# Recurrence scores on one core: one 128-column product for each block, its crossing quadrant written over by a 64-by-64 product

## What was changed

The keys with exp(-b) now stand in one piece (`KD`, 2048 columns of `ringscr`), written by one DVE instruction instead of two, and the ending keys of the first chunks apart (`KC`, 1024 columns). For each block TensorE makes one product of the block's 128 keys with its 128 queries, which gives three quadrants as wanted and a wrong crossing quadrant, and then one product of the 64 ending keys with the 64 queries of the second chunk, into partitions 0 to 63 and the last 64 of the block's columns, over the wrong quadrant. The count of products stays at four for each head.

```diff
-        KM = ringscr[:, 1024:4096].rearrange("p (b s c) -> p b s c", s=3, c=CHUNK)
-        def keys_even(h, t):
-            return ringscr[:, 1024 + (TT * h + t) * 192:1024 + (TT * h + t) * 192 + P]
-        def keys_odd(h, t):
-            return ringscr[:, 1088 + (TT * h + t) * 192:1088 + (TT * h + t) * 192 + P]
+        KD = ringscr[:, SLOT:2 * SLOT]
+        KC = ringscr[:, 1024:2048]
+        def crossing_keys(h, t):
+            return KC[:, (TT * h + t) * CHUNK:(TT * h + t + 1) * CHUNK]
...
                     for t in range(TT):
-                        for n, keys in ((2 * t, keys_even), (2 * t + 1, keys_odd)):
-                            c = slice(n * CHUNK, (n + 1) * CHUNK)
-                            pe.matmul(bank[:, c], keys(h, t), head(QD, h)[:, c], start=True, stop=True)
+                        c = slice(t * P, (t + 1) * P)
+                        pe.matmul(bank[:, c], head(KD, h)[:, c], head(QD, h)[:, c], start=True, stop=True)
+                        c = slice(t * P + CHUNK, (t + 1) * P)
+                        pe.matmul(bank[0:CHUNK, c], crossing_keys(h, t), head(QD, h)[:, c], start=True, stop=True)
...
-                    for s in range(2):
-                        ins = dve.tensor_tensor(KM[:, :, 2 * s, :], pairs_of[:, :, s, :], t5[:, :, s, :], ALU.mult)
-                    ins.then_inc(g_seq, 1)
+                    dve.tensor_tensor(KD, rflat[:, 1, :], T5, ALU.mult).then_inc(g_seq, 1)
```

More of the change, by code:

```diff
@@ L1552, in beside_i @@
                     dve.wait_ge(g_seq, 12)
-                    pairs_of = rflat[:, 1, :].rearrange("p (b s c) -> p b s c", s=2, c=CHUNK)
-                    t5 = T5.rearrange("p (b s c) -> p b s c", s=2, c=CHUNK)
-                    for s in range(2):
-                        ins = dve.tensor_tensor(KM[:, :, 2 * s, :], pairs_of[:, :, s, :], t5[:, :, s, :], ALU.mult)
-                    ins.then_inc(g_seq, 1)
+                    dve.tensor_tensor(KD, rflat[:, 1, :], T5, ALU.mult).then_inc(g_seq, 1)
                     b4 = B.rearrange("p (n c) -> p n c", c=CHUNK)
@@ L1565, in beside_i @@
                     kt, t5, qt = chunks(rflat[:, 1, :]), chunks(T5), chunks(QD)
-                    dve.tensor_tensor(KM[:, :, 1, :], rflat[:, 1, :].rearrange("p (b s c) -> p b s c", s=2, c=CHUNK)[:, :, 0, :],
+                    dve.tensor_tensor(KC.rearrange("p (b c) -> p b c", c=CHUNK), rflat[:, 1, :].rearrange("p (b s c) -> p b s c", s=2, c=CHUNK)[:, :, 0, :],
                                       T5.rearrange("p (b s c) -> p b s c", s=2, c=CHUNK)[:, :, 0, :], ALU.mult).then_inc(g_seq, 1)
@@ L1571, in beside_i @@
                     dve.wait_ge(g_seq, 16)
-                    dve.tensor_tensor(kt[:, :, 0, :], KM.rearrange("p (h t) s c -> p h t s c", t=TT)[:, :, 0, 1, :],
+                    dve.tensor_tensor(kt[:, :, 0, :], KC.rearrange("p (h t c) -> p h t c", t=TT, c=CHUNK)[:, :, 0, :],
                                       decay[:, :, 1:2].broadcast_to([P, HH, CHUNK]), ALU.mult).then_inc(g_seq, 1)
```

## The computation

```
b = jnp.cumsum(logf, axis=-2)            # within a chunk of 64 tokens
q_dec = q * jnp.exp(b)
k_dec = k * jnp.exp(-b)
k_end = k * jnp.exp(b_last - b)
attn = jnp.einsum('bhnck,bhnsk->bhncs', q_dec, k_dec)
attn = jnp.where(mask, attn, 0.0)
o_intra = jnp.einsum('bhncs,bhnsv->bhncv', attn, v)
S = dc[..., None] * S + k_end^T v        # carried from chunk to chunk; o_inter = q_dec S
```

## Baseline

| | us |
|---|---|
| median of 3 runs | 2010.9 |
| lowest and highest | 2010.51, 2010.92 |
| the profiled execution's own time | 2010.39 |
| its span (first to last instruction) | 2008.7 |
| TensorE busy | 1989.4 |
| DVE busy | 1233.6 |
| ACT busy | 870.5 |
| mean granted TensorE clock | 0.999 |

### Its profile

How to read it: one execution, slowest core, us unless ns; L and a number is a source line. 1 busy time by engine, 2 the same in 40 slices (tenths; PEclk the granted TensorE clock), 3 DMA queues, 4 the chain that set the end, 5 groups by cost and what they waited for, 6 DMA issues and landing times.

```text
span 2008.7 us, 24552 instructions
## 1 busy us (share of the span) xinstructions
PE 1989.4 (99%) x10675; PEld 1707.7 (85%) x10675; DVE 1233.6 (61%) x1099; ACT 870.5 (43%) x817; POOL 24.5 (1%) x70
## 2 busy tenths in 40 slices
PE   8999999999999999999999999999999999999997
PEld 7888988888888888888888888888988888888886
DVE  6665556646666664456666545657865764566665
ACT  6444454545444443334344435343434533344532
POOL 3000000000000000000000000000000000000000
PEclk9999999999999999999999999999999999999999
DMA  9756455575656556565656666746494756544552
GB/s 347 243 179 187 132 184 155 172 266 182 199 183 195 186 181 199 189 205 174 204 173 206 248 205 202 232 153 189 159 349 168 236 189 193 186 150 147 202 197 84
DMA packets 294909, 393.21 MB, mean 196 GB/s; under 512 B 6488, under 2 KB 225250, under 8 KB 293137
## 3 DMA queue, kind: packets, MB, share of 16 engines
q1 hardware_dynamic: 292048, 365.19, 56.1%
q0 software_dynamic: 2752, 26.44, 3.3%
HBM read 383.22 MB, written 8.39 MB: 195 GB/s over the span
## 4 chain that ended last, share of the span: by engine, by line
PE 97%; DVE 1%; DMA 1%; SPq 1%; ACT 0%; issue 0%; DVEq 0%
PE G L388 38%; PE G L392 19%; PE G L437 11%; PE G L436 11%; PE G L435 11%; PE SB L702 1%; DMA raw<-in_w_mem_kv 1%; PE OB L723 1%; DVE hl_ring L358 0%; PE G L457 0%; PE G L455 0%; PE G L456 0%; PE SB L1047 0%; DVE ahl L637 0%; PE OB L726 0%; PE SB L599 0%
## 5 line engine op out<-in xcount | busy, mean ns | idle before, releaser
L358 DVE TENSOR_TENSOR hl_ring<-raw,hl_ring 128x2048 fp32r<-128x2048 f32 (+1 forms) x347 | 781.7, 2255 | 516.0 <-ACT hl_ring L355 515.8
L355 ACT ACTIVATE hl_ring<-raw 128x2048 fp32r<-128x2048 f32 (+1 forms) x347 | 653.3, 1886 | 582.5 <-PE G L437 305.7
L388 PE MATMUL G<-ahl,hl_ring 128*128 128x512 f32 x2112 | 664.9, 396 | 0.4 <-DVE hl_ring L358 0.4
L392 PEld LDWEIGHTS G<-ahl,hl_ring 128*128 128x128 f32 x2112 | 396.7, 188 | 93.7
L392 PE MATMUL G<-ahl,hl_ring 128*128 128x256 f32 x2112 | 415.0, 278 | 0.0
L388 PE MATMUL G<-ops,hl_ring 128*128 128x512 f32 x1216 | 384.2, 397 | 0.0
L388 PEld LDWEIGHTS G<-ahl,hl_ring 128*128 128x128 f32 x2112 | 321.9, 189 | 1.0 <-DVE hl_ring L358 0.6
L392 PEld LDWEIGHTS G<-ops,hl_ring 128*128 128x128 f32 x1216 | 228.4, 188 | 53.9
L392 PE MATMUL G<-ops,hl_ring 128*128 128x256 f32 x1216 | 239.1, 278 | 0.0
L388 PEld LDWEIGHTS G<-ops,hl_ring 128*128 128x128 f32 x1216 | 185.6, 189 | 0.3
L435 PE MATMUL G<-hl_ring,hhl 128*128 128x512 f32 x352 | 136.9, 389 | 0.0
(11 more groups left out here) (365 smaller groups left out, 1704.6 us busy)
## 6 DMA issues: line engine op xcount, KB each, us to landing
raw<-in_w_in SPq DMA_DIRECT2D x120, 1024.0 KB, 5.4
raw<-in_w_out SPq DMA_DIRECT2D x48, 1024.0 KB, 5.3
raw<-in_w_ffn_gate SPq DMA_DIRECT2D x44, 1024.0 KB, 5.1
raw<-in_w_ffn_up SPq DMA_DIRECT2D x44, 1024.0 KB, 5.3
raw<-in_w_ffn_down SPq DMA_DIRECT2D x40, 1024.0 KB, 5.2
raw<-in_w_kv_shared SPq DMA_DIRECT2D x24, 1024.0 KB, 5.1
raw<-in_w_mem_kv SPq DMA_DIRECT2D x15, 1024.0 KB, 5.1
ahl<-memop_scratch POOLq DMA_DIRECT2D x2, 4096.0 KB, 15.5
```

The source lines that it names most:

```text
L355: eng.activation(hi[:, s, 0:size], raw[:, r, 0:size], ACT.Copy).then_inc(hi_ready, 1)
L358: eng.tensor_tensor(lo[:, s, 0:size], raw[:, r, 0:size], hi[:, s, 0:size].bitcast(F32), ALU.subtract).then_inc(lo_ready, 1)
L388: eng.matmul(G[:, 2 * pair + b, :], hi[:, s, w], p.rhs(k), start=first and q == 0, stop=False)
L392: last = eng.matmul(G[:, 2 * pair + b, 0:TOK], lo[:, s, w], p.rhs(k)[:, 0, :], start=False, stop=final and q == len(ks) - 1)
```

## A guess before measuring

TensorE, busy 1989.4 of 2008.7 us, bounds the kernel. A block goes from 0.415 to 0.66 us through switches and bare loads: +0.245 for 16 blocks, +3.9 us, on 2010.9 makes 2014.8 us; range 2010.3 to 2016.9.

## Timing with the edit

Change in run time: +0.19%.

| | median us | runs |
|---|---|---|
| before | 2010.74 (2009.84 to 2012.33) | 21 |
| changed | 2014.32 (2013.56 to 2015.68) | 21 |

The ratio is 1.0019, with a 95% interval of 1.0012 to 1.0025: the change costs 3.6 us (2.4 to 5.0). The interval leaves out 1, so the change is slower; its middle lies just under the 0.2% that was the bound of "same", and its upper end just above. The forecast was +3.9 us. The profiled execution took 2014.21 us with a span of 2012.5, 3.8 over before.

The account below looks back on a forecast made before the run.

Parts of the forecast that it names:

- the bound of "same": Whole time: a difference of 0.2%, 4.0 us, is about what a measurement can tell from none.
- the cover of ACT's and DVE's splits: Behind the score products: over 7 us of slack cover splits 0.5 us later; without it, up to 4 us in all.
- The price: Tile switch around each small product: 0.09 us each way, read from the forgetting attention's 128-to-48-row switch and back.
- The first rival: Small products: column switch free, loads still pulled ahead; -0.5 to +0.4 us, 2010.8 in the middle; chance 18%.
- the second: Small products: switch costs 0.09 us but float32 loads stay hidden in it; +1.5 us, 2012.4; chance 12%.
- the heavy ones: Small products: drain of the whole product tail, +7.1 us, or 64-column load no shorter than 128, +5.6; chance 20% together.
- The 0.05 for a bare load of 64 columns: Small product's uncovered float32 weight load behind the switch: 0.05 us, taken as half of the 128-column load.
- The 0.10 for one of 128 columns: Uncovered float32 load of the next large product behind a switch: 0.10 us.
- the load before the transpose: From a head's last small pass to the transpose: 128 weight columns, bare load taken as 0.10 us.
- large to small would be 0.25: Last large pass to first small one: 0.11 streaming, 0.09 switch and 0.05 load, 0.25 us.
- small to large 0.245: Small pass to next large one or transpose: 0.055 streaming, 0.09 switch and 0.10 load, 0.245 us.
- the two chances of 0.58 and 0.40: Whole time: 0.58 for the same within 0.2%, 0.40 for slower by over 0.2%.

Follow-up runs that it names:

- gate_rows: Kernel before with the forgetting attention's gate products on 128 rows instead of 48, the added rows zeroed by a DVE memset: 2010.14 us, ratio 1.0000.
- grouped: Changed kernel with each head's two large products first, then both small ones, so half the tile switches: 2012.10 us, ratio 1.0008 against before.
- gate_early: Kernel before with gate products on 128 rows and the zeroing memset at the start of the phase, where DVE idles: 2008.90 us, ratio 0.9992.
- all_small: Changed kernel with every score product in a 64-column tile, three a block, in both column halves: 2010.37 us, ratio 0.9999 against before.
- full_tile: Kernel before with each block's first product streaming 128 queries instead of 64, the second writing over the last 64 columns: 2010.58 us, ratio 1.0001.

## Looking back

### Why the prediction was right

**The bound.** That TensorE is the path and takes every nanosecond held: the stretch grew by 3.62 us and the span behind it by nothing more. No wait of TensorE appeared between 180 and 260 us, so the cover of ACT's and DVE's splits was there.

**The mechanism.** The price was read off another product, whose tile differs in rows and not in columns. Switches of columns cost the same: 0.093 in and 0.097 out, against 0.096 and 0.093 where gate_rows took them away. What TensorE does in those 0.09 us no run shows. They are the same behind passes of 64, 128 and 256 columns in float32 (0.097, 0.093, 0.096) and of 256 in bfloat16 (0.093), so they don't grow with what was streamed before. The first rival, a free column switch, falls by the load rows and by grouped; the second, loads hidden in the switch, by the 0.107 and 0.214 after it; the heavy ones, because the pause is 0.09 and the small load costs 0.05 and not 0.10.

**The terms.** The 0.05 for a bare load of 64 columns, which no row of before had, measured 0.107 - 0.055 = 0.05. The 0.10 for one of 128 columns measured 0.214 - 0.110 = 0.10 behind the first switch of a head. One term was too large: the load before the transpose. It is also of 128 columns, but the interval after it grew only from 0.119 to 0.167, by 0.048. Its load lasts 0.14 us, as the small ones do, where that of L1043 takes 0.19. So a head grew by (1.247 + 0.167) - (0.835 + 0.119) = 0.46 us instead of 0.49, and eight by 3.7 instead of 3.9; 3.62 is what the stretch has, since the products between the heads gain some 0.07 us back.

**Where it shows.** I had said that large to small would be 0.25 and small to large 0.245. They are 0.20 and 0.15. The record of the first product behind a switch starts with its load, and the bare load appears one interval later. My own rows showed it: the first product of the earlier trace rows is recorded at 312.27, 0.03 us behind its load, and the next one 0.18 later. The sum wasn't touched, but whoever had looked for my 0.25 us would have called the bare loads hidden. They would have had to look at the interval after.

**The range and the side.** The estimate lay 0.1 us under the bound of 0.2%, which made the two chances of 0.58 and 0.40 nearly a toss; 3.6 us fell on the side of "same". That side was luck as much as forecast: the transpose's load alone, which I had 0.05 us a head too large, is 0.4 us in all. Its sign was never in doubt from the sum.

### What to carry to other kernels

Before a product is made smaller, look at what tile of the array it then gets: one size of tile among products of another costs 0.09 us on each side and the cover of the next weight load on top, more than a pass saved. If small tiles are wanted, put all of them together and fill both column halves. A lone small operand is better padded to the full size with zeros; that is shown here for rows, in gate_early, and for columns not tried. And read a local gain between two fixed records of the trace and not in the whole time; so also a padding that is paid for on another engine's chain is found.

### What the runs showed of the hardware

- A switch of tile size costs the same for rows and columns: 0.096 and 0.093 us (128 to 48 rows and back, gate_rows against before), 0.093 and 0.097 us (128 to 64 columns and back).
- The load behind a switch isn't pulled ahead: bare, it costs 0.05 us for 64 float32 columns, 0.10 for 128 and 0.048 for the load of a float32 transpose.
- The page "TensorEngine Tiling (Array Packing)" of the Trainium skill, "Key Properties", has different tiles work in parallel; the trace agrees: float32 passes in the two column halves started 0.007 us apart, and their loads too (184.01 and 184.02 in all_small).
- Loads of 64 float32 columns follow each other at 0.058 us, of 128 at 0.112. Under the latter, full_tile's head with 128 streamed columns in half of its products takes 0.835 us, as does that of before with 64 in all of them.
- Behind its opening this kernel on one core repeats to 0.02 us: the time between two fixed products at 413 and 1937 us is the same in all ten traces within that (1523.64 to 1523.66), while the opening varied by 1.6 us.
